# The Mixer's rotated tiles: both stream parts in one 512-column product, the halves of the bank added by VectorE

## What was changed

In the twelve split tiles (L2852 before) the high weight is multiplied with both stream parts by one 512-column product into the whole bank, and the low weight with the high part into the left half. ScalarE copies the right half, scaled, to RAW, and VectorE adds the scaled left half to it before the rotation. The key tile and the two gate tiles keep their products. The counts and the semaphore in the MLA stage only make a semaphore common to both.

```diff
@@ -1205,7 +1205,7 @@
                 self.var = shared("norm_vars", 2)
                 self.std = sig("mla_std")
                 self.latents = sig("mla_latents")
-                self.q_tiles = sig("mla_q_tiles")
+                self.q_tiles = shared("proj_parts", 8)
                 self.q_copied = shared("rope_raw", 8)
                 self.q_turned = shared("rope_turned", 4)
                 self.q_ready = shared("rope_rotated", 4)
@@ -2729,6 +2729,7 @@
                 self.x_high, self.x_split = stream_split(1, 1)
                 self.key_tile = sig("mix_key_tile", 1)
                 self.raw = shared("rope_raw", 13, 1)
+                self.low_kept = shared("proj_parts", 12, 1)
                 self.turned = shared("rope_turned", 13, 1)
                 self.rotated = shared("rope_rotated", 13, 1)
                 self.values = shared("proj_tiles", 3, 1)
@@ -2815,6 +2816,9 @@
 
                 return ps[:, i % 2, 0:TL]
 
+            def low_tile(self, i):
+                return ps[:, i % 2, TL:2 * TL]
+
             def turned_tile(self):
                 return ps[:, 2, 0:TL]
 
@@ -2833,6 +2837,10 @@
 
             def y_tile(self, m):
                 return ps[:, 4 + m // 2, m % 2 * TL:(m % 2 + 1) * TL]
+
+            def scale_of(self, i):
+
+                return HD ** -0.5 if self.ROTATED[i][0] in ("qa", "kr") else 1.0
 
             def heads(self, j):
 
@@ -2853,11 +2861,24 @@
                                            stop=k == KD - 1 and weights is low_part)
                     L.inc(mm, self.w_used)
 
+                def wide_products(i, x_ready=None):
+
+                    u = self.unit_of(i)
+                    L.wait(self.w_split, u + 1)
+                    high_part, low_part = self.parts(u)
+                    for k in range(KD):
+                        if x_ready:
+                            L.wait(x_ready, k + 1)
+                        pe.matmul(ps[:, i % 2, :].rearrange("p (j t) -> p j t", j=2), high_part[:, k, :], XS[:, :, k, :],
+                                  start=k == 0, stop=False)
+                        mm = pe.matmul(self.tile(i), low_part[:, k, :], XS[:, 0, k, :], start=False, stop=k == KD - 1)
+                    L.inc(mm, self.w_used)
+
                 def project(i):
                     if i >= 2:
                         L.wait(self.raw, i - 1)
                     if i:
-                        products(self.unit_of(i), self.tile(i), self.x_split if i == 1 else None)
+                        wide_products(i, self.x_split if i == 1 else None)
                         return
                     slot_ready(L, self.first)
                     wv = self.weights(0, 512)
@@ -3083,7 +3104,7 @@
                 begin(L, "act")
 
                 def keep_raw(i):
-                    part, u = self.ROTATED[i][0], self.unit_of(i)
+                    u = self.unit_of(i)
                     if u is None:
                         L.wait(self.key_tile, 1)
                     else:
@@ -3091,10 +3112,11 @@
                     if i >= 2:
                         L.wait(self.rotated, i - 1)
 
-                    scale = HD ** -0.5 if part in ("qa", "kr") else 1.0
-                    L.inc(act.activation(RAW[i % 2], self.tile(i), ACT.Copy, scale=scale), self.raw)
-                    if u is not None:
-                        self.round_weights(L, u + UNITS)
+                    if u is None:
+                        L.inc(act.copy(RAW[i % 2], self.tile(i)), self.raw)
+                        return
+                    L.inc(act.activation(RAW[i % 2], self.low_tile(i), ACT.Copy, scale=self.scale_of(i)), self.low_kept)
+                    self.round_weights(L, u + UNITS)
 
                 def exps(p):
                     L.wait(self.neg, p + 1)
@@ -3201,6 +3223,10 @@
                 def rotate(i):
                     part, t = self.ROTATED[i]
                     cos, sin = (COS_A, SIN_A) if i < 5 else (COS_R, SIN_R)
+                    if i:
+                        L.wait(self.low_kept, i)
+                        L.inc(v.scalar_tensor_tensor(out=RAW[i % 2], in0=self.tile(i), scalar=self.scale_of(i), in1=RAW[i % 2],
+                                                     op0=ALU.mult, op1=ALU.add), self.raw)
                     L.wait(self.raw, i + 1)
                     L.inc(v.tensor_tensor(R1, RAW[i % 2], cos, ALU.mult))
                     L.wait(self.turned, i + 1)
```

## What the kernel has to compute

```python
h = x @ w_in
qa, ka, va, qr, kr, vr, gr = jnp.split(h, IN_SPLITS, axis=-1)
qa = apply_rope(qa..., rope_cos, rope_sin)          # 4 tiles of 128 features
ka = apply_rope(ka..., rope_cos, rope_sin)          # 1 tile
y_attn = sliding_window_sink_attention(qa, ka, va, sinks)
qr = apply_pair_rotation(qr..., ret_cos, ret_sin)   # 4 tiles
kr = apply_pair_rotation(kr..., ret_cos, ret_sin) * (HEAD_DIM ** -0.5)   # 4 tiles
y_ret = multiscale_retention(qr, kr, vr, gr)
return jnp.concatenate([y_attn, y_ret], axis=-1) @ w_out
```

## The kernel as it stood

| | us |
|---|---|
| median of 3 runs | 2292.06 |
| span of the profiled execution | 2284.7 |
| TensorE matmul busy | 2007.9 (88%) |
| VectorE busy | 1204.4 (53%) |
| ScalarE busy | 802.8 (35%) |
| L2852, the split products of a tile, x672 in the profile | 88.3 busy |
| stretch 1476 to 1492 us: PE, DVE, ACT busy | 16.00, 13.47, 8.44 of 16.00 |

### One profiled run, no edit

How to read it: one execution, slowest core, us unless ns; L and a number is a source line. 1 busy time by engine, 2 the same in 40 slices (tenths; PEclk the granted TensorE clock), 3 DMA queues, 4 the chain that set the end, 5 groups by cost and what they waited for, 6 DMA issues and landing times.

```text
span 2284.7 us, 45948 instructions
## 1 busy us (share of the span) xinstructions
PE 2007.9 (88%) x17988; PEld 1547.4 (68%) x17989; DVE 1204.4 (53%) x2457; ACT 802.8 (35%) x1574; POOL 28.2 (1%) x39
## 2 busy tenths in 40 slices
PE   7999988676779988676777999998999999998998
PEld 3567555344449855344445888887888888887887
DVE  3787322111227622111125766878767777878766
ACT  2233111000014411000013655556555655555554
POOL 0000000000000000000000000100001000100000
PEclk9999999888989999888898999999999999999999
DMA  9979899999998699999999656243656546244541
GB/s 391 374 293 365 369 430 431 431 431 431 431 423 308 257 398 431 431 431 431 431 431 357 212 160 220 82 144 136 203 153 209 185 150 221 91 137 140 199 147 61
DMA packets 273701, 660.36 MB, mean 289 GB/s; under 512 B 6433, under 2 KB 203057, under 8 KB 248497
## 3 DMA queue, kind: packets, MB, share of 16 engines
q1 hardware_dynamic: 273120, 656.73, 73.9%
q10 hardware_dynamic: 464, 2.05, 0.2%
HBM read 657.69 MB, written 1.06 MB: 288 GB/s over the span
## 4 chain that ended last, share of the span: by engine, by line
PE 66%; DMA 19%; DVE 8%; issue 3%; ACT 2%; SPq 1%; another core or an unknown queue 1%; DVEq 0%; ACTq 0%; PEldq 0%
PE ps L2526 19%; DMA ring<-in_moe_w_up 10%; PE ps L2531 10%; PE ps L1877 8%; DMA arena<-in_moe_w_up 4%; PE ps L2852 4%; PE ps L1906 3%; DMA A<-in_moe_w_up 2%; DMA SPARE<-in_conv_w_in 2%; PE ps L1859 2%; PE ps L1827 1%; SPq L3430 1%; PE ps L2311 1%; PE ps L2313 1%; PE ps L2312 1%
## 5 line engine op out<-in xcount | busy, mean ns | idle before, releaser
L2526 PE MATMUL ps<-XS,WS 128*128 128x512 f32 x1280 | 449.8, 397 | 8.1 <-DVE WS L2507 8.0
L2507 DVE TENSOR_TENSOR WS<-ring,WS 128x1024 fp32r<-128x1024 f32 (+1 forms) x272 | 324.0, 1193 | 175.4 <-ACT WS L2502 174.9
L2502 ACT CAST WS<-ring 128x1024 fp32r<-128x1024 f32 (+1 forms) x272 | 278.4, 1025 | 263.5 <-PE ps L2531 259.3
L2531 PE MATMUL ps<-XS,WS 128*128 128x256 f32 x1280 | 357.1, 279 | 0.0
L2157 DVE TENSOR_TENSOR RS<-RS,ps 64x256 f32<-64x256 f32 x70 | 29.6, 423 | 570.4 <-ACT RS L1966 570.4
L1877 PE MATMUL ps<-ring,RS 128*32 128x256 f32 x2176 | 236.6, 451 | 83.4 <-DMA ring<-in_moe_w_up 33.2
L2526 PEld LDWEIGHTS ps<-XS,WS 128*128 128x128 f32 x1280 | 240.2, 188 | 68.6 <-issue 5.9
L2531 PEld LDWEIGHTS ps<-XS,WS 128*128 128x128 f32 x1280 | 241.1, 188 | 0.0
L1877 PEld LDWEIGHTS ps<-ring,RS 128*32 128x32 f32 x2176 | 125.1, 129 | 147.5 <-issue 126.6
L2526 PE MATMUL ps<-HS,WS 128*128 128x512 f32 x616 | 217.1, 398 | 0.0
L1877 PE MATMUL ps<-arena,RS 128*32 128x256 f32 x1120 | 162.9, 456 | 53.7 <-DMA A<-in_moe_w_up 27.7
(11 more groups left out here) (418 smaller groups left out, 3567.3 us busy)
## 6 DMA issues: line engine op xcount, KB each, us to landing
ring<-in_ffn_w_gu SPq DMA_DIRECT2D x88, 1024.0 KB, 7.3
arena<-in_moe_w_down SPq DMA_DIRECT2D x32, 2048.0 KB, 48.0
ring<-in_moe_w_up SPq DMA_DIRECT2D x32, 2048.0 KB, 46.4
ring<-in_moe_w_down SPq DMA_DIRECT2D x32, 2048.0 KB, 46.3
ring<-in_moe_w_gate SPq DMA_DIRECT2D x32, 2048.0 KB, 45.7
ring<-in_w_mod SPq DMA_DIRECT2D x23, 2048.0 KB, 12.4
ring<-in_ffn_w_down SPq DMA_DIRECT2D x32, 1408.0 KB, 6.4
SPARE<-in_moe_w_gate SPq DMA_DIRECT2D x16, 2048.0 KB, 43.4
```

What stands on the lines that cost most here:

```text
L2502: L.inc(L.eng.copy(self.parts(u)[0], source), self.w_high)
L2507: L.inc(L.eng.tensor_tensor(wl, self.unit(u)[1], high(wh), ALU.subtract), self.w_split)
L2526: L.eng.matmul(ps[:, bank, :].rearrange("p (j t) -> p j t", j=2), wh[:, i, :], moving[:, :, k, :], start=k == 0, stop=False)
L2531: mm = L.eng.matmul(ps[:, bank, 0:TL], wl[:, i, :], moving[:, 0, k, :], start=False, stop=k == total - 1)
```

## A guess before measuring

The prediction took TensorE, never idle in the Mixer's rotated tiles, as the bound. Per layer, six stalls of 1.2 us (7.2 us) less 0.5 us for the products gave about +13.5 us for two layers: 2305.5 us, range 2297 to 2313.

## Measured

New time over old: 1.0063, so slower.

The kernel after takes 2304.36 us, the median of 4 runs (2302.74 to 2307.20), against 2291.34 us for the kernel before in the runs taken with it. The ratio is 1.0063, 95% interval 1.0050 to 1.0076: slower by 0.63%, 11.5 to 17.4 us. The sum of the prediction gave 2305.5 us.

A forecast was written before the change was run, and what follows sets the result against it.

The forecast's parts named there:

- The products gain about 0.04 us a tile: Mixer's rotated tiles on TensorE: eight wide-narrow pairs take 2.83 us against 2.87, about 1 us for 24 tiles.
- Plain steps fit, steps with a mask, a normalisation or a correction don't: Mixer steps: VectorE's plain step of about 3.1 us fits TensorE's 3.3; with a mask, normalisation or raw correction it doesn't.
- Each stall is worth 1.2 us: Turning products in the Mixer: about 1.3 us late after a mask or normalisation, less slack, each place worth 1.2 us.
- Six places in each layer: Mixer stalls per layer: correction at step 2, masks at 3, 7, 11, normalisations at 5 and 9; 7.2 us.
- The second correction is harmless: Mixer corrections: only the one at step 2 was counted among the six stalls; no other correction was given a cost.
- The strongest other way, that VectorE drains in its idle gaps: Mixer: turning products hardly wait, only the small product gain is left, 2291 us; chance of within 0.2% 0.09.
- Little is won back later: Steps after the stalls: they are TensorE's own, so little of the lost time is won back.
- The total: Whole kernel: about +13.5 us over two layers, 2305.5 us, range 2297 to 2313; chance of slower 0.88.

## Review

### Why the prediction was right

The main cause of the slowdown is where the new VectorE addition stands in VectorE's order. RAW, the copy of a projected tile, is ready for TensorE's turning product only when this addition is done, and the addition is issued behind the other work of the step: mask, normalisation or correction, and weight split. TensorE waited for it at seven of the twelve tiles in each layer, 7.5 us in the first. With wide products and no addition the kernel took 2287.30 us (ratio to the kernel before 0.9991, 0.9978 to 1.0004), with narrow products and the addition 2303.85 us (1.0062), and with all of the change but the additions moved ahead of the other work of the step 2286.29 us (0.9990). The change itself measured 2304.36 us (1.0063).

- **The products gain about 0.04 us a tile.** Right. With the addition left out, or moved up, the twelve steps between the first and the last turning product took 0.75 and 0.54 us less than before: 0.06 and 0.05 us a tile. A wide and a narrow product together take 0.35 us, three narrow ones 0.36 us: nearly the same for the same columns, in two instructions or three. The Trainium skill, "TensorE: Matmul & The Clock Gate", section "Back-to-back issue gap", gives 518 cycles for 512 columns and 262 for 256, which by estimate is 780 against 786 cycles for each k, or 0.02 us for a tile's eight at 2.4 GHz; the traces agree that there is a small gain, but show 0.05 to 0.06 us, over twice that. The same section's 131 ns for a 512-column product in a sustained stream isn't met here: the chain of waits shows 0.23 to 0.24 us, and the measurement decides.

- **Plain steps fit, steps with a mask, a normalisation or a correction don't.** Right. At tiles 6, 8, 10 and 12 no turning product waits. At the six places that were named, tiles 2, 3, 5, 7, 9 and 11, the step grew by 1.01 to 1.38 us, 7.28 us in all, 1.21 on average. The plain steps still grew by 0.05 to 0.09 us, though the wide products should have shortened them (with the addition left out they took 3.86, 3.21, 3.87 and 3.20 us, with the change 4.02, 3.35, 4.02 and 3.29). Each of them begins with the turning product of its predecessor, and where that one had waited its record is 0.70 us in place of 0.59.

- **Each stall is worth 1.2 us.** The mechanism was right, the size somewhat low. The lateness was forecast at 1.3 us, less the slack in between. The waits were 0.84 to 1.17 us, about 1.1 on average, and a turning product that had waited took 0.27 us more of the chain of waits (0.70 against 0.43). That is about 1.35 us a stall. Seven of them in the first layer, 7.5 + 7 x 0.27 = 9.4 us, less 0.75 for the products, make 8.7 us; the steps grew by 8.76 us.

- **Six places in each layer.** One short. Tile 1 waits too, 1.09 us, and its step grew by 1.21 us: ahead of its weight split (1450.72) VectorE makes four half-height sums of 0.42 us for the key tile in place of one full one, 1.77 us by their rows, and the turning product came at 1452.34 instead of about 3.30 us behind the one before at 1447.83. The prediction counted the work beside the rotations and overlooked that the first rotation is longer than the others.

- **The second correction is harmless.** Right, as it was left out of the count: at tile 4 the step is 6.88 us before and after. TensorE has 3.57 us of other products there.

- **The strongest other way, that VectorE drains in its idle gaps.** It didn't, because the gaps stood in other places than the late work. Between 1449 and 1499 us of the kernel before VectorE idled 6.9 us in five waits for a turning product, those of tiles 0, 4, 6, 8 and 10. At tiles 1, 2, 3, 5, 7, 9 and 11 it didn't wait for the turning product at all, and these are the seven where TensorE waits after the change. VectorE's multiplication of the turned tile, before and behind the mask of 1476 to 1479 us, in the kernel before:

```profile
1475.15 0.42 DVE L3207 TENSOR_TENSOR arena<-ps,arena 128x256 f32<-128x256 f32 x1 [1.03 <-PE ps L2874]
...
1480.75 0.42 DVE L3207 TENSOR_TENSOR arena<-ps,arena 128x256 f32<-128x256 f32 x1
```

  Behind the mask VectorE was already later than the turning product of 1479.67; that cost nothing as long as TensorE didn't wait for VectorE there. Moving the addition ahead of the mask makes the other outcome true: TensorE's waits show no turning product, though VectorE is busy 15.11 of 16 us. The Trainium skill, "Perfetto Trace Analysis", section "Optimization Strategy", says to find the gaps of the engine, then what ends them, and to make those dependencies start sooner; the run with the additions moved up agrees.

- **Little is won back later.** Right by the trace for the stages right behind the tiles: from the gates to the next feed-forward stage 75.92 us before and 75.94 us after.

- **The total.** Forecast +13.5 us, measured +13.0 us by the medians, +14.4 us by the ratio. The terms were less exact than that: the traces hold 8.76 and 8.75 us in the two layers, 17.5 us, where 6.7 us a layer were forecast, for one stall too few and stalls priced too low. 17.5 us is just above the interval (11.5 to 17.4 us). Where the 3 us and more between traces and medians are isn't settled. Single runs of the kernel before spread from 2283.08 to 2294.60 us on one chip, and a profile is one run. In the six profiles the stretch from the last turning product of the first layer to the first of the second varied from 466.39 to 471.32 us, and it was long in a kernel without stalls too (470.85 us with the addition left out), while the twelve steps of each kernel agreed within 0.1 us between its two layers. The closeness of the total is in part luck.

### What to carry to other kernels

An instruction added to an engine that isn't the bottleneck is priced by where it stands in that engine's queue and by who waits for it, not by the engine's free time. A quick sign in the trace of before: where the helper never waits for the bottleneck it has no time to spare at that point, and the seven tiles where VectorE didn't wait were the seven that stalled. Lay the engine's work between two releases beside the bottleneck's period, step by step with every irregular piece (here a mask, a normalisation, a longer first step): each piece that doesn't fit is a stall, and issuing the awaited instruction as soon as its inputs are there can take the stalls away without taking any work away. A rate gain from fewer, wider products has to be read from a place where the kernel already uses them: here it was 0.05 us of a 2.87 us tile.

### What the runs showed of the hardware that wasn't expected

A turning product that had to wait cost more than its wait: it occupied 0.70 us of the chain of waits, against 0.43 us when its operand was ready. RAW, the operand that came late, is the one that streams through; the weights of this product are the constant turning matrix. Still their load waited too, since it stands behind the same wait. The load and the product of tile 7, first in the kernel after, then with the additions moved up:

```profile
1484.18 0.30 PEld L2895 LDWEIGHTS ps<-arena 128*128 128x128 f32 x2 [1.41 <-DVE arena L3228]
1484.18 0.70 PE L2895 MATMUL ps<-arena 128*128 128x256 f32 x2 [1.10 <-DVE arena L3228]
```

```profile
1478.94 0.31 PEld L2895 LDWEIGHTS ps<-arena 128*128 128x128 f32 x2
1479.06 0.59 PE L2895 MATMUL ps<-arena 128*128 128x256 f32 x2
```

When the operand is ready the load starts 0.12 us ahead of the product, beside the product before; after a wait both start together and the product's record is 0.11 us longer. The other 0.16 us of the 0.27 is overlap: the ready product starts at 1479.06, while the product before it (1478.94, 0.28 us long) ends at 1479.22 by the profile, and after a wait there is nothing to overlap with. The ends of TensorE's products are modelled in the profile, so this division is an estimate; no run changes the load alone.
